# The table copy of an encoder layer's retrieval stage moves from SyncE's queue to GpSimd's

## The edit

SyncE issues only the first 38 blocks of the copy, those before the attention (one more than before ahead of the loads of `w_uq`); its later places in the queue hold loads alone. GpSimd, done with its matrices and when `w_uq` has landed, issues the other 90 MB in pieces of 512 rows (2 MB), of u and v in turn, and waits before each piece for the one two places back. Then, as before, it waits for the whole copy and issues the gathers.

```diff
+SYNC_BLOCKS = 38
+POOL_ROWS = 512
...
+        uv_rest = [sem(f"uv_rest{n}") for n in range(2)]
...
-                copy_rows((9, 7, 6, 4)[q])
+                copy_rows((9, 7, 6, 5)[q])
...
-            def behind(key):
-
-                kind, i = key
-                if kind == "gates":
-                    return 0 if i == 0 else 2
-                if kind == "mix":
-                    return {0: 21, 1: 10}.get(i, 1)
-                return {"mo": 4 * i, "pq": 4}.get(kind, 1)
-
...
                 load_slab(n)
-                copy_rows(behind(plan[n][0]))
...
-            copy_rows(2 * (NK * NK // COPY_ROWS) - copied[0])
...
+            pool.wait_ge(d_wuq, 16 * 9)
+            pieces = 0
+            for at in range(COPY_ROWS * SYNC_BLOCKS // 2, NK * NK, POOL_ROWS):
+                rows_here = min(POOL_ROWS, NK * NK - at)
+                for n, table in enumerate((peer_u, peer_v)):
+                    if pieces >= 2:
+                        pool.wait_ge(uv_rest[pieces % 2], 16 * (pieces // 2))
+                    pool.dma_start(UV[at:at + rows_here, D * n:D * n + D], table[at:at + rows_here, :]).then_inc(uv_rest[pieces % 2], 16)
+                    pieces += 1
+
...
             for n in range(2):
-                pool.wait_ge(uv_in[n], 16 * (NK * NK // COPY_ROWS))
+                pool.wait_ge(uv_in[n], 16 * SYNC_BLOCKS // 2)
+            for n in range(2):
+                pool.wait_ge(uv_rest[n], 16 * (pieces // 2))
```

## The computation

```python
h = h + mixer_block(rms_norm(h, g_mix), ...)          # state-space branch + latent attention, gated
h = h + memory_cross_attention(rms_norm(h, g_mem_q), rms_norm(mem, g_mem_kv), ...)
h = h + peer_ffn(rms_norm(h, g_peer), w_q, sub_keys, peer_u, peer_v)
return rms_norm(h, g_final)

def peer_ffn(...):                                    # for each block of 128 tokens
    q = (xc @ w_q).reshape(T, 8, 2, 128)
    s = einsum('thsd,hsnd->thsn', q, sub_keys)
    ...                                               # top 16 of each half, top 16 of their 256 sums
    u = take(u_emb, idx, axis=0)                      # (128 tokens, 8 heads, 16, 1024)
    act = gelu(einsum('thkd,td->thk', u, xc))
    vv = take(v_emb, idx, axis=0)
    return einsum('thk,thkd->td', gate * act, vv)
```

## Baseline

| quantity | value |
|---|---|
| median of 3 runs | 2117.39 us (2112.38 to 2117.55) |
| profiled execution | 2110.85 us, span 2108.4 us |
| TensorE (PE) busy | 1790.2 us, 85% |
| VectorE (DVE) busy | 1430.6 us, 68% |
| ScalarE (ACT) busy | 733.6 us, 35% |
| GpSimd (POOL) busy | 706.9 us, 34% |
| moved by GpSimd's queue | 537.95 MB |
| moved by SyncE's queue | 198.07 MB |

### Its profile

The page is one execution under the profiler, slowest core; times in us unless marked ns, Lnnn a source line. Parts: engine busy times, 40 slices in busy tenths (PEclk is TensorE's granted clock), DMA queues, the critical chain, the costliest instruction groups (busy, mean ns, idle before and its releaser), DMA issues.

```text
span 2108.4 us, 19385 instructions
## 1 busy us (share of the span) xinstructions
PE 1790.2 (85%) x5959; PEld 991.8 (47%) x5959; DVE 1430.6 (68%) x2951; ACT 733.6 (35%) x1949; POOL 706.9 (34%) x659
## 2 busy tenths in 40 slices
PE   5887798999999989879788978978878978978776
PEld 5545433877997675334333333433333433433332
DVE  5598576343453256787787687677777877777765
ACT  3334344223243223334334333333433333343333
POOL 6990000000000023344354443444444334445441
PEclk9998799999999999999999989989998999989899
DMA  9798998987786989999999999999999999999996
GB/s 242 157 247 222 261 295 235 280 267 245 240 281 209 300 316 363 361 413 421 417 422 421 417 421 422 417 421 421 419 419 419 416 414 418 421 405 418 422 414 265
DMA packets 200480, 737.25 MB, mean 350 GB/s; under 512 B 32389, under 2 KB 99130, under 8 KB 134842
## 3 DMA queue, kind: packets, MB, share of 16 engines
q0 software_dynamic: 74112, 537.95, 62.0%
q1 hardware_dynamic: 126266, 198.07, 32.9%
HBM read 731.78 MB, written 136.31 MB: 412 GB/s over the span
## 4 chain that ended last, share of the span: by engine, by line
PE 38%; DMA 27%; DVE 19%; issue 7%; SPq 3%; ACT 3%; POOL 2%; DVEq 0%; ACTq 0%; POOLq 0%
PE bank L1623 19%; PE bank L1894 16%; DMA R<-uv_rows,R 11%; DMA WS<-uv_rows,R 8%; DMA slabs<-uv_rows,R 6%; DVE R L1032 3%; DVE R L1495 2%; PE bank L1928 2%; SPq L558 2%; DMA uv_rows<-in_peer_v 1%; DVE R L1445 1%; DVE R L1446 1%; DVE R L1448 1%; PE bank L1612 1%; DVE R L1447 1%
## 5 line engine op out<-in xcount | busy, mean ns | idle before, releaser
L1894 PE MATMUL bank<-R 128*128 128x512 f32 x1368 | 682.5, 644 | 143.5 <-ACT R L969 141.7
L2073 POOL DMA_INDIRECT R<-uv_rows,R x342 | 379.2, 1109 | 517.7 <-PE bank L1894 490.1
L1495 DVE CUSTOM_DVE_ANT_0 R<-R,XN 128x1024 f32<-128x1024 f32 x342 | 419.6, 1227 | 167.2 <-DMA R<-uv_rows,R 153.2
L1894 PEld LDWEIGHTS bank<-R 128*128 128x128 f32 x1368 | 275.3, 206 | 521.7 <-issue 314.2
L962 ACT ACTIVATE R<-R 128x2 f32<-128x2 f32 (+1 forms) x257 | 52.2, 203 | 807.9 <-DVE R L1495 807.6
L2073 POOL DMA_INDIRECT WS<-uv_rows,R x86 | 96.1, 1117 | 706.7 <-DMA uv_rows<-in_peer_v 605.5
L1623 PE MATMUL bank<-R 128*64 128x64 f32 (+6 forms) x776 | 188.5, 391 | 43.2 <-DMA R<-XN 13.1
L1894 PE MATMUL bank<-slabs,R 128*128 128x512 f32 x336 | 164.4, 630 | 33.8 <-ACT R L969 33.8
L1894 PE MATMUL bank<-WS,R 128*128 128x512 f32 x344 | 167.2, 627 | 25.5 <-ACT R L969 25.5
L969 ACT ACTIVATE R<-cst,R 128x128 f32<-128x128 f32 x512 | 177.6, 394 | 8.4
L1623 PEld LDWEIGHTS bank<-R 128*64 128x64 f32 (+3 forms) x776 | 92.8, 159 | 110.1 <-issue 56.7
(11 more groups left out here) (228 smaller groups left out, 2142.4 us busy)
## 6 DMA issues: line engine op xcount, KB each, us to landing
uv_rows<-in_peer_u SPq DMA_DIRECT2D x64, 1024.0 KB, 16.5
uv_rows<-in_peer_v SPq DMA_DIRECT2D x64, 1024.0 KB, 17.6
slabs<-in_w_in SPq DMA_DIRECT2D x17, 512.0 KB, 5.5
slabs<-in_w_mem_kv SPq DMA_DIRECT2D x8, 1024.0 KB, 6.3
slabs<-in_w_peer_q SPq DMA_DIRECT2D x8, 1024.0 KB, 25.4
R<-uv_rows,R POOLq DMA_INDIRECT x342, 20.1
slabs<-in_w_in SPq DMA_DIRECT2D x4, 1024.0 KB, 14.4
slabs<-in_w_ssm_glu SPq DMA_DIRECT2D x16, 256.0 KB, 4.2
```

The costliest lines, as they stand in the source:

```text
L1495: dve.tensor_tensor_reduce(prod, rings[i % RING][:, 0:D], xn[:, t, :], 1.0, 0.0, ALU.mult, ALU.add, act_row[:, s:s + 1]).then_inc(dots, 1)
L1894: last = pe.matmul(ps[2 * (t % 2) + n][:, :], diag[s], v[:, D + 512 * n:D + 512 * n + 512], start=(s == 0), stop=(s == TOPK - 1))
L2073: pool.indirect_dma_start(out=rings[i % RING], out_offset=None, in_=UV, in_offset=bass.IndirectOffsetOnAxis(ap=idx[t][:, s:s + 1], axis=0) ...
```

## On the chip

The kernel now needs 6.7% more time.

The kernel became slower: 2257.32 us (median of 4 runs, 2252.23 to 2263.56) against 2117.24 us, a ratio of 1.0666 (95% interval 1.0642 to 1.0691), or +140 us. TensorE's busy time hardly moved (1814.0 us after, 1790.2 us before); what grew is one stretch in which it stands idle.

A forecast was written before the change was run, and what follows sets the result against it. The prediction took TensorE to bound the mixing stage and DMA the gathers that end the kernel. Late slabs +170 us, earlier release -8 and the fifth block +4 led to 2280 us, range 2125 to 2380.

The forecast's parts named there:

- The main cause: Mixing stage: weight slabs come late beside the unpaused copy, so the stage ends near 700 instead of 530 us, +170 us.
- The queues take turns by packets, not by bytes: Copy beside loads: the two queues alternate packet by packet, whatever the packets' size; sharing by bytes would give 2111 us.
- The price of a turn: Mixing stage: each load packet waits 0.26 us for a copy packet plus about 0.05 of its own, some 68 us a pair.
- The price of a load packet with no copy in the way: Weight loads: a 512 B packet's own time, about 0.05 us, drawn from half a MB landing in 5.5 us alone.
- An earlier end of the copy wins at most 8 us: Before the final gathers: indices ready near 756 us, first gather at 764.45 us, so earlier release gives -8 us.
- The fifth block ahead of w_uq costs 4 us: Ahead of the w_uq loads in SyncE's queue: one more copy block issued there adds +4 us.

## Afterwards

### Why the prediction was right

The forecast was 2280 us (2125 to 2380), slower, because GpSimd's unpaced copy would make the weight slabs of the mixing stage late; measured were 2257.32 us against 2117.24.

**The main cause.** Beside a copy that never pauses, the weight loads of the mixing stage (the stage behind attention, which reads its weights as eight pairs of slabs, one for the gates and one for the mixing) came late. While the copy had work queued, the 16 DMA engines passed about as many load packets as copy packets, though a copy packet has 4 KB and a load packet 0.5 KB: in 177 us of that stage the copy's queue passed 11,005 packets and the loads' queue 10,955, but 43.72 MB against 5.49 MB. A pair of slabs is 224 load packets of 512 B on each engine and so took about 59 us (gates loads issued at 427.34, 489.05, 548.49 and 604.81 us), where TensorE uses a pair in 20 us. The mixing stage went from 160 to 309 us, which is 148 of the 153 us between the profiled executions. Two runs show that it is the copy's running on beside the loads: with the same copy on the same GpSimd queue, but each block let go only at its old place among the loads, the kernel took 2117.94 us (1.0022 of the kernel before, 1.0012 to 1.0032); with one piece in flight instead of two, so that the copy's queue runs empty after each piece, it took 2126.21 us.

**"The queues take turns by packets, not by bytes": right on the mean, and tested on the loads' side.** The prediction read it from a load that took 25.4 us for 1 MB beside the gathers, 0.40 us a row, where a gathered row alone takes 0.32. With the same load bytes in rows twice as long a pair took 35 us instead of 59, near 128 / 224 of it; loads that lived on left-over bandwidth would not have gained. On the other queue's side no run varied the packet, since a copy in half rows kept packets of 4,096 B. But in the kernel before, beside gathers in rows of 8 KB, a load passed 1,034 packets to 1,072 of the gathers, 21.5 x 16 / 1,034 = 0.333 us each, where the same rows of 1 KB took 139 x 16 / 8,667 = 0.257 us beside the copy's packets of 4 KB. That fits turns, though gathers and copy differ in more than the packet's size. The equality is one of means: in stretches of 4 us the trace has between 0.25 and 3.1 load packets to a copy packet, and with the copy in half rows the mean was 1.21. That an engine alternates strictly isn't shown, and what makes the ratio swing is open.

**The price of a turn: too high.** The prediction took 0.26 us for the copy packet and added about 0.05 us for the load's own, 68 us a pair. Measured are 177 x 16 / 11,005 = 0.257 us a turn. With hardly a load in the way (305 to 340 us of the same execution) a copy packet took 35 x 16 / 2,318 = 0.242 us:

```profile
q0 software_dynamic: 2318, 9.23, 99.3%
q1 hardware_dynamic: 277, 0.14, 1.9%
```

So a load packet added about 0.015 us and not 0.05. A pair took 59 us, the copy was through near 635 us and not 680, and the late slabs cost 148 us and not 170. The stretches of the profiled executions add up to 153 us (148.4 for the slabs, 7.3 for a later start of the stage, 7.7 less for the earlier release, 5.1 elsewhere), where the forecast's sum had 166; the medians differ by 140 us, because the profiled executions were a short one before and the longest one after. So the 23 us between 2280 and 2257 us are this term only in part. The stated range was wide, 255 us.

**The price of a load packet with no copy in the way: also too high.** The 0.05 us was drawn from half a MB that lands in 5.5 us; over its 64 packets an engine that is 0.086 us, and the prediction doesn't say how 0.05 came of it. With the copy's queue empty 1,210 packets passed in 2 us, 0.026 us each. This term is the excess in the price of a turn. It also helped to make the forecast for the run with one piece in flight 29 us too long (2155 us at the lowest, measured 2126.21), together with the gap after a piece, which was put at 2 us, where in 4 us only 36 copy packets passed: gaps between pieces are enough to feed the loads.

**"An earlier end of the copy wins at most 8 us": right.** The wait between the first indices and the first gather fell from 8.6 to 0.9 us, though the copy ended some 280 us before it was needed. This bounded the change from the start: nothing else waited for the copy.

**"The fifth block ahead of w_uq costs 4 us": not isolated.** SyncE issues one block of the copy more than before ahead of the loads of `w_uq`. The load of the positions, which stands behind both, was issued at 241.36 us instead of 235.56, 1.7 us of which the trace shows earlier, ahead of the block; the mixing stage began 7.3 us later. In the four other runs with this block it began 2.8 to 5.2 us later. No run took the block alone away.

**TensorE's clock** was granted at 0.78 on the mean of the longer mixing stage, between its two levels of 1.2 and 2.4 GHz (0.5 and 1.00), instead of 1.00, and 679 matmuls were busy for 176 us instead of 158 for 680. It was at 1.00 from 395 to 409 us and from 640 us on, where TensorE was busy nearly throughout, and at 0.72 on the mean from 409 to 632 us, where it was busy 93 of 223 us. In that stretch the chain of waits holds no matmul, only slabs, their split and SyncE's issues, so the longer matmuls cost nothing there; the chain's first run of 80 matmuls, granted 0.92 on the mean from 373 to 395 us, took 21.88 us instead of 20.18, and these 1.7 us are what the chain shows of the clock.

### What to carry to other kernels

Before a bulk copy is moved to a second queue, count packets, not bytes: beside the copy that never ran empty, a pair of loads took about (its packets per engine) x (the time of a copy packet), 224 x 0.257 us. That is a first estimate: with the copy in half rows the loads did better than one for one, 1.21 packets to a copy packet. In one queue the order of issue decides how much copy goes ahead of each load, and that pace is lost in the move; it has to be put back, with a semaphore at the old places (2117.94 us here) or with gaps (one piece in flight, 2126.21 us). And look first at what waits for the copy's end: here it was 8.6 us.

### What the runs showed of the hardware that was not expected

- A load packet of 512 B beside a 4 KB packet of a copy from DRAM to DRAM costs the copy little: 0.257 us a copy packet with loads, 0.242 us in a stretch with hardly any (2,318 packets in 35 us on 16 engines).
- A load packet of 1 KB took 0.257 us on the mean beside the copy's packets of 4 KB and 0.333 us beside gathered rows of 8 KB, each at about equal numbers of packets.
- Loads in rows of 512 B pass at 0.026 us a packet and engine when their queue is alone (1,210 packets in 2 us on 16 engines).
- Copy runs of 2 KB from GpSimd's queue show up as packets of 4,096 B (10,903 for 44.66 MB), while loads in rows of 512 B keep one packet a row. The copy in half rows ran at 284 GB/s instead of 247; run length, piece size and pieces in flight changed together, so the reason is open.
